# Norms of a three-block transformer kernel: one table set, the next norm's sum taken from weighted squares, the stream's own sum later, fewer unread products

## The edit

- Ln and Exp are served from one table set, loaded by `preload_act_table_set` ahead of the norms.
- The next norm's sum is taken from the squares of x times sqrt(g^2 + eps), with eps^2 as bias, so it needs no value of the other sum. The factors are made once, in block 1. The stream's own squares, sum and root come later; the products of that sum are divided around the next layer's first products.
- At the feed-forward norms the squares and the root move ahead of copies and subtractions of weight halves.
- Unread products: none at the experts' end and at the retrieval's end, none in the mixed norm, 5 for 12 at the first feed-forward norm, 10 for 26 at the third, 6 new ones ahead of the last norm's sum.
- In an item of the experts the last transpose comes after the first weight product of the down projection.

```diff
-                    pe.wait_ge(nar_g, e * 4 + 4)
-                    pe.wait_ge(nar_b, e * 4 + 3)
-                    turned(3)
                     pe.wait_ge(nar_xe, e + 2)
                     for k in range(4):
+                        if k == 1:
+                            pe.wait_ge(nar_g, e * 4 + 4)
+                            pe.wait_ge(nar_b, e * 4 + 3)
+                            turned(3)
...
-                unread("f1", E, 12)
+                unread("f1", E, 5)
...
-                unread("o1", E, 14)
-                mean_squares(1, E)
-                unread("x2", E, 22)
+                mean_square_next(1, E)
+                mean_square_out(1, E, 0, 4)
...
                 columns("kc", 0, hT, "x2")
+                mean_square_out(1, E, 4, DC)
...
-                mean_squares(2, E)
-                unread("x3", E, 26)
+                mean_square_next(2, E)
+                mean_square_out(2, E, 0, 5)
...
                     columns_of_parts(3, "qk3", i, h_high, h_low, "x3")
+                    if i == 0:
+                        mean_square_out(2, E, 5, DC)
...
+                mean_square("attn3", E, m["sq"][:, 0:4, :], 4)
                 mean_square("conv3", E, m["sq"][:, 4:8, :], 4)
-                mean_square("attn3", E, m["sq"][:, 0:4, :], 4)
-                unread("mixed3", E, 20)
...
-                unread("f3", E, 26)
+                unread("f3", E, 10)
...
-                mean_square("o3", E, m["sq"], DC)
+                unread("o3", E, 6, 5)
+                mean_square("o3", E, m["sq"], DC, 4)
...
-            def squares_twice(s, A_):
-
-                g = A[s]["v"]["g_final"]
+            def squares_next(s, A_):
+
                 for i in range(DC // 2):
                     sc.wait_ge(*at(f"x_out{s}:{i}"))
-                    act(A_, A[s]["sq"][:, 2 * i:2 * i + 2, :], xT[:, 2 * i:2 * i + 2, :], ACT.Square, f"sq:o{s}:{i}")
                     for c in (2 * i, 2 * i + 1):
-                        act(A_, sq_next[s][:, c, :], xT[:, c, :], ACT.Square,
-                            *([f"sq:x{s + 1}:{i}"] if c % 2 else []), scale=g[:, c:c + 1])
-
-            def two_roots(s, A_):
-                sc.wait_ge(*at(f"under_roots:{s}"))
-                act(A_, roots[s], roots[s], ACT.Ln)
+                        act(A_, A[s]["sq"][:, c, :], xT[:, c, :], ACT.Square,
+                            *([f"sq:x{s + 1}:{i}"] if c % 2 else []), scale=gain_roots[s][:, c:c + 1])
+                for i in range(DC // 2):
+                    act(A_, sq_next[s][:, 2 * i:2 * i + 2, :], xT[:, 2 * i:2 * i + 2, :], ACT.Square, f"sq:o{s}:{i}")
...
+            def inverse_root(tag, A_, dst, bias, chunks=DC):
+
+                sc.wait_ge(*at(f"ms:{tag}"))
+                act(A_, dst, bank_of(f"ms:{tag}")[:, 0:T], ACT.Ln, f"free:ms:{tag}", scale=D / (P * chunks), bias=bias)
                 sc.wait_ge(*A_.now())
...
+                act(A_, dst, dst, ACT.Exp, f"rs:{tag}", scale=-0.5)
...
-                squares_twice(1, A_)
-                two_roots(1, A_)
+                sc.preload_act_table_set(LN_EXP)
+                squares_next(1, A_)
+                inverse_root("x2", A_, roots[1], eps_squared[1])
...
-                squares("f2", A_, xT, m["sq"], DC, "x_mixed2:{}".format)
+                sc.preload_act_table_set(LN_EXP)
+                squares("f2", A_, xT, m["sq"], 4, "x_mixed2:{}".format)
                 highs(24, 2)
+                squares("f2", A_, xT, m["sq"], DC, "x_mixed2:{}".format, 2)
                 highs(25, 2)
                 root("f2", A_, m)
...
-                squares_twice(2, A_)
+                sc.preload_act_table_set(LN_EXP)
                 highs(0)
-                two_roots(2, A_)
+                squares_next(2, A_)
+                inverse_root("x3", A_, roots[2], eps_squared[2])
...
+                sc.preload_act_table_set(LN_EXP)
                 squares("o3", A_, xT, m["sq"], DC, "x_out3:{}".format)
                 root("o3", A_, m)
```

More of the change, by code:

```diff
@@ L163 @@
 R_LEN = {s: sum(n for _, n in v) for s, v in ROWS.items()}
+LN_EXP = "natural_log_exp_and_others"
 MOE_IN = [("b_down", D), ("b_gu", 16 * E_N)]
@@ L237, in build @@
         unit = small[:, 96:97]
+        eps_squared = {s: small[:, 96 + s:97 + s] for s in (1, 2)}
+        gain_roots = {s: small[:, 92 + 8 * s:100 + 8 * s] for s in (1, 2)}
         psum = ctx.enter_context(nc.psum_tensor("psum", [P, 8, 512], F32))
@@ L618, in build @@
         sq_next = {s: A[s + 1]["siga" if s == 1 else "mixed"] for s in stages if s + 1 in stages}
-        roots = {s: A[s + 1]["t1"] for s in sq_next}
+        roots = {s: A[s + 1]["t1"][:, 1, :] for s in sq_next}
         def mod_cols(s, k, n=0):
@@ L675, in turned_rows, with mean_square @@
                 mm.then_inc(*E.up(tag))
-            def mean_square(tag, E, sq, chunks):
-                ps = bank(f"ms:{tag}")
+            def mean_square(tag, E, sq, chunks, b=None):
+                ps = bank(f"ms:{tag}", b)
                 for c in range(chunks):
@@ L684, in mean_square, with mean_square_next, mean_square_out, unread @@
                 mm.then_inc(*E.up(f"ms:{tag}"))
[L686 to L700, removed]
+            def mean_square_next(s, E):
+                mean_square(f"x{s + 1}", E, A[s]["sq"], DC, 4 if s == 1 else 0)
+            def mean_square_out(s, E, first, last):
+                ps = bank(f"ms:o{s}", 5 if s == 1 else 1) if first == 0 else bank_of(f"ms:o{s}")
+                for c in range(first, last):
+                    if c % 2 == 0:
+                        pe.wait_ge(*at(f"sq:o{s}:{c // 2}"))
+                    mm = pe.matmul(ps[:, 0:T], ones[:, :], sq_next[s][:, c, :], start=(c == 0), stop=(c == DC - 1),
+                                   skip_group_check=True)
+                if last == DC:
+                    mm.then_inc(*E.up(f"ms:o{s}"))
+            def unread(tag, E, n, b=None):
+                ps = bank(f"unread:{tag}", b)
                 for _ in range(n):
@@ L1613, in low_parts, with gains_of_next @@
                 tt(V, low[:, c, :], whole[:, c, :], high[:, c, :].bitcast(F32), ALU.subtract, f"parts:{tag}:{c}")
[L1615 to L1624, removed]
+            def gains_of_next(V):
+                for s, roots_of in gain_roots.items():
+                    g, eps = A[s]["v"]["g_final"], A[s + 1]["v"]["eps"]
+                    tt(V, roots_of, g, g, ALU.mult)
+                    tt(V, eps_squared[s], eps, eps, ALU.mult)
+                    wait_own(V)
+                    ts(V, roots_of, roots_of, eps, None, ALU.add, None, f"gains_squared:{s}")
             def scaled_next(s, V, c):
                 ve.scalar_tensor_tensor(A[s + 1]["sq"][:, c, :], xT[:, c, :], A[s]["v"]["g_final"][:, c:c + 1],
-                                        roots[s][:, 1, :], ALU.mult, ALU.mult).then_inc(*V.up(f"scaled:x{s + 1}:{c}"))
+                                        roots[s], ALU.mult, ALU.mult).then_inc(*V.up(f"scaled:x{s + 1}:{c}"))
             def gained_next(s, V):
+                ve.wait_ge(*at(f"rs:o{s}"))
                 wait_own(V)
@@ L1635, in gained_next @@
                     ve.scalar_tensor_tensor(xT[:, c, :], xT[:, c, :], A[s]["v"]["g_final"][:, c:c + 1],
[L1636 removed]
+                                            A[s + 1]["rs"], ALU.mult, ALU.mult).then_inc(*V.up())
             def scaled_parts(tag, V, m, src, sq):
@@ L1781, in masks, with residual @@
                     ve.tensor_copy(masks_16[s], m["r"]["mask"]).then_inc(*masks_set.up(f"mask{s}"))
-            def residual(s, tag, V, gate, n0=None):
+            def residual(s, tag, V, gate, next_low=None):
                 for i in range(4):
@@ L1792, in residual @@
                                                 ALU.mult, ALU.add).then_inc(*V.up(*names))
+                    if i == 2 and next_low is not None:
+                        lows(next_low, s)
             def residual_sum(s, tag, V, gate):
@@ L1829, in mix1 @@
                 attention(1, 16, V, m)
+                gains_of_next(V)
                 lows(4, 1)
@@ L2085, in mix2 @@
                     lows(k, 2)
+                gained_next(1, V)
                 ve.wait_ge(*at("kcmp"))
@@ L2090, in mix2 @@
                   .then_inc(*V.up("free:vcmp"))
+                lb, one_lb = small[:, 128:132], small[:, 132:136]
+                tt(V, small[:, 136:140], m["v"]["lb0"], m["v"]["lb1"], ALU.subtract, "lb_diff")
                 lows(5, 2)
@@ L2246, in mix2 @@
                 lows(23, 2)
-                residual(2, "out2", V, mod_cols(2, 2))
+                residual(2, "out2", V, mod_cols(2, 2), 24)
             def peer():
                 m, V = A[2], sig[2, "ffn", "vector"]
-                lows(24, 2)
-                lows(25, 2)
                 scaled_parts("f2", V, m, xT[:, :, :], m["sq"])
-                for k in range(26, 32):
+                for k in range(25, 32):
                     lows(k, 2)
@@ L2457, in peer @@
                     v_low(p)
+                lows(0)
```

(71 more changed lines are left out.)

7 lines of the change are left out of this document (1 added, 6 removed).

## The computation

```python
def rmsnorm(x, g):                       # eps 1e-5 in block 1, 1e-6 in blocks 2 and 3
    y = x * lax.rsqrt(jnp.mean(x * x, axis=-1, keepdims=True) + eps)
    return y * g
...
# end of block s                          # start of block s + 1
return rmsnorm(x, final_g)                # h = rmsnorm(x, g_mix) * (1 + sc) + sh
...
# block 1: mixer, then 32 experts, top 4 of them per token (moe_ffn)
# block 2: mixer, then retrieval from 128 x 128 rows (peer)
# block 3: mixer whose output joins two branches, each normed, then a gated feed-forward part
mixed = concatenate([rmsnorm(attn, g_attn_out), rmsnorm(conv, g_conv_out)])
```

## Baseline

| | us |
|---|---|
| median of 3 runs (2890.18 to 2898.1) | 2894.58 |
| the profiled execution, its own time | 2892.35 |
| its span | 2890.6 |
| TensorE busy | 2760.3 (95%) |
| VectorE busy | 1416.6 (49%) |
| ScalarE busy | 1207.2 (42%) |
| chain of work that ended last, share of TensorE | 89% |
| table loads of ScalarE in the record helper L2569 | 35 of 1.28 each |
| the copy of a weight half on ScalarE, L2618, mean of one | 1.054 |
| mean granted TensorE clock | 0.984 |

### One profiled run, no edit

The page is one execution under the profiler, slowest core; times in us unless marked ns, Lnnn a source line. Parts: engine busy times, 40 slices in busy tenths (PEclk is TensorE's granted clock), DMA queues, the critical chain, the costliest instruction groups (busy, mean ns, idle before and its releaser), DMA issues.

```text
span 2890.6 us, 54886 instructions
## 1 busy us (share of the span) xinstructions
PE 2760.3 (95%) x21288; PEld 2215.2 (77%) x21288; DVE 1416.6 (49%) x2958; ACT 1207.2 (42%) x2129; POOL 73.5 (3%) x140
## 2 busy tenths in 40 slices
PE   6999999999999999999989999999999999998997
PEld 5779865555656565655878989999998888888997
DVE  2545522122222222222346548887657777666773
ACT  3434422222222222222245454467775455555772
POOL 0000000000000000000000000000001000000000
PEclk9999989999999999999999999999999999999998
DMA  5775789999999999999375546655557777533452
GB/s 243 276 281 201 273 333 422 422 422 422 422 422 422 422 422 422 422 422 377 124 300 204 190 157 222 217 185 179 169 173 254 240 238 244 207 118 116 161 189 89
DMA packets 114937, 796.61 MB, mean 276 GB/s; under 512 B 13680, under 2 KB 13680, under 8 KB 22128
## 3 DMA queue, kind: packets, MB, share of 16 engines
q1 hardware_dynamic: 103536, 753.97, 67.2%
q0 software_dynamic: 11264, 40.71, 4.0%
HBM read 776.54 MB, written 18.09 MB: 275 GB/s over the span
## 4 chain that ended last, share of the span: by engine, by line
PE 89%; ACT 4%; DVE 3%; DMA 2%; issue 1%; POOL 0%; DVEq 0%; ACTq 0%; SPq 0%; POOLq 0%
PE psum L1028 16%; PE psum L784 15%; PE psum L1382 12%; PE psum L1348 11%; PE psum L1057 8%; PE psum L986 4%; PE psum L996 2%; PE psum L654 2%; PE psum L1474 2%; PE psum L1367 2%; PE psum L1007 2%; PE psum L800 1%; PE psum L711 1%; DMA weight_ring<-in_stream 1%; ACT work L2569 1%
## 5 line engine op out<-in xcount | busy, mean ns | idle before, releaser
L1929 DVE TENSOR_TENSOR work<-psum,work 128x256 f32<-128x256 f32 x132 | 56.1, 425 | 718.9 <-PE psum L1007 718.9
L1608 DVE TENSOR_TENSOR ring_parts<-weight_ring,peer_parts 128x1024 fp32r<-128x1024 f32 x218 | 262.4, 1223 | 260.8 <-ACT peer_parts L2618 214.3
L2618 ACT ACTIVATE peer_parts<-weight_ring 128x1024 fp32r<-128x1024 f32 x218 | 225.1, 1054 | 267.9 <-PE psum L784 130.6
L1382 PE MATMUL psum<-v_high,h_low 128*128 128x512 f32 x1024 | 253.0, 389 | 2.9 <-ACT v_high L2961 2.9
L1028 PE MATMUL psum<-weight_ring,work 128*64 128x256 f32 x2112 | 243.4, 383 | 0.8 <-ACT work L2754 0.8
L1057 PE MATMUL psum<-work 128*64 128x512 f32 x1056 | 233.9, 595 | 0.0
L1382 PEld LDWEIGHTS psum<-v_high,h_low 128*128 128x128 f32 x1024 | 192.1, 188 | 42.9 <-issue 3.0
L1028 PEld LDWEIGHTS psum<-weight_ring,work 128*64 128x64 f32 x2112 | 149.8, 138 | 92.8 <-issue 26.8
L2261 DVE TENSOR_TENSOR ring_parts<-weight_ring,peer_parts 128x1024 fp32r<-128x1024 f32 x128 | 156.8, 1225 | 102.2 <-ACT peer_parts L2917 101.9
L2961 ACT ACTIVATE v_high<-weight_ring 128x1024 fp32r<-128x1024 f32 x128 | 135.8, 1061 | 169.8 <-PE psum L1382 169.8
L2417 DVE TENSOR_TENSOR ring_parts<-weight_ring,v_high 128x1024 fp32r<-128x1024 f32 x128 | 156.9, 1226 | 78.1 <-ACT v_high L2961 78.1
(11 more groups left out here) (320 smaller groups left out, 4736.4 us busy)
## 6 DMA issues: line engine op xcount, KB each, us to landing
weight_ring<-in_stream SPq DMA_DIRECT2D x455, 1024.0 KB, 5.4
work<-in_stream SPq DMA_DIRECT2D x198, 1024.0 KB, 14.1
chunkbuf<-in_stream SPq DMA_DIRECT2D x66, 1024.0 KB, 14.4
peer_scores<-chunkbuf POOLq DMA_DIRECT2D x61, 256.0 KB, 5.4
chunkbuf<-peer_scores POOLq DMA_DIRECT2D x61, 256.0 KB, 2.9
work<-in_rows POOLq DMA_DIRECT2D x1, 1312.0 KB, 16.9
xT<-in_x POOLq DMA_DIRECT2D x1, 1024.0 KB, 10.5
work<-in_ctx POOLq DMA_DIRECT2D x1, 1024.0 KB, 18.8
```

Source lines behind the costliest of these rows:

```text
L1382: mm = pe.matmul(psum[:, 2 * t + h, :], wt[:, t * P:(t + 1) * P], v[:, h * 512:(h + 1) * 512], start=(first and k == 0), stop=False, skip_ ...
L1608: ve.tensor_tensor(split[s].at(ring_parts, q), split[s].at(ring, q), high_halves[:, q % HIGHS, :].bitcast(F32), ALU.subtract).then_inc(spl ...
L2618: sc.activation(high_halves[:, q % HIGHS, :], split[s].at(ring, q), ACT.Copy).then_inc(split[s].high, 1)
```

## A guess before measuring

The prediction took TensorE, 95% busy, to bound the kernel. Its terms, 4 + 7 + 2 + 9 + 3 + 1.3 + 4 = 30 us saved, gave 2865 us, range 2852 to 2880.

## Measured

Run time went down by 0.66%.

The changed kernel takes 2876.26 us in the median (four executions, 2871.24 to 2877.66) against 2894.01 us; the ratio is 0.9934, 95% interval 0.9918 to 0.995. So it is faster by 17.8 us, where 29.6 were forecast. The profiled execution has a span of 2875.9 us, 14.7 us less than that of before.

What follows compares the result with a forecast made beforehand.

Steps and rivals of the forecast that it cites:

- Both later feed-forward norms: Two table loads of 1.28 us and two weight-half copies of 1.05 us leave each norm's path: 4.5 us each, 9 together.
- Behind the experts: One sum instead of two: block 2's first product at 1376 instead of 1385.44, 9 us; four products return, 7 net.
- The mixed norms: At the norm of the mixed branches in block 3, the change gives 3 us.
- the last norm: At the kernel's end one load goes and six unread products cut the sum from 6.71 to about 4: 4 us.
- The experts: Moving the last transpose frees 0.72 us in each of 33 items, 24 us; the full weights' queue leaves 4 us.
- Block 1: At the experts' first norm, the change gives 1.3 us.
- The retrieval's end: Same gain as at the experts' end but less, 2 us: weight half and other squares precede ScalarE's root.
- The way it might have ended slower: Without filler TensorE stays at half clock through the next mixer's first columns, 2899 us; slower at all: chance 0.02.

## Review

### Why the forecast had the direction and missed two fifths of the size

**Main cause.** The kernel became 17.8 us faster because the logarithm and exponential of its norms no longer load a table each on the path from the sum to the next product, and because the order was changed and the filler shortened so that this could show. Without the explicit loads the same change took 2898.3 us, against 2876.3 with them and 2894.0 before: 22 us hang on the loads. The two traces lie 23.6 us apart, 13.0 of it idle time of TensorE and 10.6 the same products at a lower granted clock. The loads alone, in the old order, gave 10.9 us (2895.9 to 2885.0). The new order without them gives nothing (4 us slower than before); with them it gives another 7 to 9 us (17.8 less 10.9, or 2885.0 to 2876.3; the kernel before measured 2894.0 beside one and 2895.9 beside the other). Two places show why: in the old order the first product behind the experts started where the filler ended, 1.6 us after its operand was ready, and at block 3's feed-forward norm the scaling waited 0.9 us for weight halves.

The forecast was 29.6 us faster, 2865 us, within 2852 to 2880. That 2876 lies inside is in part luck: the terms for the experts, block 1 and the retrieval's end were too high by some 22 us together, and the others too low by 7.

**Both later feed-forward norms, 9 us forecast:** 5.0 + 4.2 = 9.2 measured. The reasoning, two loads of 1.28 us and two weight copies out of the way at each, held: at both norms the time from the sum's start to the first product fell from 11.29 to 6.83 us, 4.46 for the forecast 4.5. Without the explicit loads it was 9.4.

**Behind the experts, 7 us net forecast** from one sum instead of two, no filler, a logarithm and exponential without a load, and four products of the other sum coming back in the next mixer: 9.0 with that mixer counted in. The first product came 14.5 us after the last scatter for 23.6 before, close to the forecast's 14.2 (1376 less 1361.8). One load is part of it: without the explicit loads the time from the sum's end to the first product was 3.59 us for 2.32. That the stretch as a whole was 14.5 us there too is chance, as its sum got the full clock sooner (4.48 us for 5.71). The four products took 1.9 us in the next mixer, which still grew by only 0.1, at a mean granted clock of 0.99 for 0.96 before.

**The mixed norms, 3 us forecast, the last norm, 4:** 6.0 and 5.9. Both too small. At the mixed norms 2.7 us are the loads' (21.76 us without the explicit ones, 19.06 with them) and the rest the order's. The 20 unread products there had not been the limit: in the kernel before they ended 1.17 us ahead of the first product. At the end the sum fell from 6.71 to 3.69 us (3.0), a load went (1.3), and the sum started 1.6 us sooner behind the last weight product, as its new bank need not be read out first. The forecast had the first two and not the bank. Fillers and bank were not tried apart.

**The experts, 4 us forecast: 2.2 us lost.** This step failed. The forecast took TensorE's only written wait in an item, 0.72 us per item, for one that vanishes when the transpose moves, and limited the gain by the weights' queue alone. But a second releaser stood beside the first: ScalarE's copy of the next item's rows ended within 0.02 us of it in the kernel before. It became a wait of 0.60 us in all 33 items, and the divided down projection took 7.31 us for 7.09. With the transpose put back the items took 973.0 us, as before, against 975.4. The forecast rightly saw the weights' queue as too slow, but it was not yet the limit: only when ScalarE made that copy first, which cut the item to 29.26 us, did landing times grow to 26.7 us and TensorE wait for weights, at 29.84 us per item.

**Block 1, 1.3 us forecast: 9.0 lost.** The forecast left out the new factors sqrt(g^2 + eps): a few small functions, but ahead of weight copies in both queues. They cost 3.1 us of waiting for 0.2, and products at half clock behind it. With them made at the start of the block that stretch was back at 18.4 us (24.6 in the change, 18.5 before) and the kernel took 2871.9 us, 4.4 less, a difference within the noise of the medians. Of the rest 3.3 us lie between 102 and 178 us, where the code is the same and the granted clock fell to 0.83 between 100 and 120 us in this profile (1.00 before); a profile of nearly the same kernel, with only VectorE's low half moved, kept 1.00 there and took the stretch in 72.4 us for 75.9. So those 3.3 are chance, not the change. In three more traces with the same code in block 1 the experts began at 391.2 to 393.3 us, for 388.6 before and 397.7 in the change's own: by these traces the change itself costs block 1 some 2.5 to 4.6 us, and the rest of the 9.0 is the clock of one trace. The forecast 1.3 us came at the norm itself (31.6 to 30.4 us) and were lost at the router behind it, whose products had less filler ahead and ran longer at half clock (7.40 for 6.23 us).

**The retrieval's end, 2 us forecast: 4 lost** with the following mixer (+6.8, -4.9, +2.2 by the stretches). This step failed too. The forecast, which feared only for the root on ScalarE, left out VectorE's order, whose first low weight half now waits for ScalarE ahead of an eviction. TensorE's wait there rose from 0.88 to 7.12 us. Part of that wait is the joint set's own load, which stands ahead of ScalarE's copies there (5.69 us without the explicit loads). With this half put back behind the residual the wait was 0.88 again and 3.8 us came back up to block 3's first product. But 3.05 us of wait for ScalarE's copies stayed, 3.4 us went again in block 3's projections and attention at a mean granted clock of 0.94 for 1.00, and the median moved by only 1.2 us. So VectorE's order made the 7.12 us wait, while putting it back alone gains nothing measurable.

**The way it might have ended slower**, the clock staying low in block 2's first columns, didn't come about: they took 7.50 us for 7.31.

Beside the pages: the Trainium skill, in "ScalarE: Activation LUTs", section "What ACT_TABLE_LOAD costs", gives 1283 ns for a load and some 1380 ns of drain with it, 2.66 us for every switch. The load agrees with the trace to the nanosecond. The drain isn't seen: in the kernel before a load starts at 2669.37, and the function behind it at 2670.67; and taking out two loads at that norm moved the first product by 2.57 us, 1.28 each. The measurement decides. On the weights' queue its page "DMA: Bandwidth & Descriptors", section "Bandwidth", gives 425 GB/s for 16 MB read by one core; the 422 GB/s here, in pieces of 1 MB, agree.

### What to carry to other kernels

When one engine's only written wait is to be removed, look up every semaphore at that place and when each was last raised: here the next one had been raised 0.02 us apart from the first, and a wait of 0.72 us became one of 0.60. A filler that keeps the clock up has to be measured against the chain it covers, and cut again whenever the chain gets shorter. Two equal stretches can hide two differences: compare them part by part, the waits and the products' lengths apart. Moving an instruction that waits for another engine ahead of one that does not is a move in both engines' queues; look at what stands behind it.

### What had not been expected of the hardware

Automatic placement loaded a table for the logarithm and another for the exponential at each norm, although one set holds both: 104 loads in the kernel before and 89 after, the 66 in the experts' loop the same. The Trainium skill, in "ScalarE: Activation LUTs", section "Table sets: the hidden batching unit", counts one load for a logarithm and an exponential in a row; here that held only once the joint set had been loaded by hand.

The weights' queue moved 422 GB/s whether an item took 29.26 us or 29.46, and even at 29.26 TensorE showed no wait for it for the first 880 us; only the landing time told, growing by some 0.5 us per item in the kernel before (9.8 us early, 23.7 at the end).

A wait of 2.4 us near 102 us was followed in some profiles by a stretch at the low clock (1.2 GHz), and in others of the same code not: the same eight products behind it took 2.08 or 1.13 us. Such chances move a profile by 3 to 4 us, a fifth of what the change gave.
